# Norms by token halves, and the first slab after a norm multiplied by token halves

**Profiler page.** One profiled execution on the slowest core, in us unless ns is written; L12 is line 12 of the kernel. 1 busy time (PEld: TensorE's weight loads), 2 busy tenths in 40 slices (PEclk: granted clock), 3 DMA queues, 4 the chain that ended last, 5 costly groups with the idle time before them and its releaser, 6 DMA issues.

```text
span 1569.4 us, 24503 instructions
## 1 busy us (share of the span) xinstructions
PE 1543.6 (98%) x9645; PEld 1343.4 (86%) x9645; DVE 1099.9 (70%) x1489; ACT 837.8 (53%) x1120; POOL 19.1 (1%) x42
## 2 busy tenths in 40 slices
PE   8999999999999999999999999999999999999998
PEld 8988978888888889888988888888889888888886
DVE  7999776667665677876676567756677776676566
ACT  7877653344544455666454345534456566454343
POOL 1011000000000000000000000000000000000000
PEclk9999999999999999999999999999999999999999
DMA  8432545557466564524545655465565515545652
GB/s 256 127 108 82 201 135 187 189 189 254 141 195 199 187 207 141 168 75 135 176 147 187 201 200 202 147 203 171 187 207 142 181 62 138 184 135 189 211 188 108
DMA packets 206876, 264.53 MB, mean 169 GB/s; under 512 B 14170, under 2 KB 176340, under 8 KB 206804
## 3 DMA queue, kind: packets, MB, share of 16 engines
q1 hardware_dynamic: 206740, 263.52, 52.4%
q10 hardware_dynamic: 64, 0.02, 0.0%
HBM read 262.47 MB, written 1.05 MB: 168 GB/s over the span
## 4 chain that ended last, share of the span: by engine, by line
PE 94%; DVE 3%; ACT 2%; DMA 0%; issue 0%; DVEq 0%; SPq 0%; ACTq 0%
PE bank L454 46%; PE bank L492 24%; PE bank L496 13%; PE bank L1972 1%; DVE wl L440 1%; PE bank L925 1%; PE bank L1986 1%; PE bank L1352 1%; PE bank L2001 1%; ACT wh L414 1%; DVE norm_small L836 1%; PE bank L772 1%; PE bank L1339 1%; ACT sq L811 0%; PE bank L2095 0%; PE bank L1976 0%
## 5 line engine op out<-in xcount | busy, mean ns | idle before, releaser
L421 DVE TENSOR_TENSOR wl<-raw,wh 128x2048 fp32r<-128x2048 f32 (+1 forms) x227 | 506.7, 2238 | 102.0 <-ACT wh L414 99.2
L414 ACT CAST wh<-raw 128x2048 fp32r<-128x2048 f32 (+1 forms) x234 | 434.9, 1864 | 87.6 <-PE bank L454 86.7
L492 PE MATMUL bank<-u_parts,wh 128*128 128x512 f32 x1664 | 424.1, 392 | 0.9 <-DVE u_parts L888 0.9
L492 PEld LDWEIGHTS bank<-u_parts,wh 128*128 128x128 f32 x1664 | 303.0, 189 | 59.1 <-issue 1.1
L454 PE MATMUL bank<-u_parts,wh 128*128 128x256 f32 (+1 forms) x1344 | 251.6, 288 | 0.9 <-DVE small L2417 0.9
L496 PEld LDWEIGHTS bank<-u_parts,wl 128*128 128x128 f32 x1664 | 231.2, 190 | 15.5
L496 PE MATMUL bank<-u_parts,wl 128*128 128x256 f32 x1664 | 243.2, 282 | 0.0
L454 PEld LDWEIGHTS bank<-u_parts,wh 128*128 128x128 f32 (+1 forms) x1344 | 207.6, 190 | 5.7 <-issue 4.1
L454 PE MATMUL bank<-u_parts,wl 128*128 128x256 f32 (+1 forms) x672 | 189.6, 282 | 0.0
L454 PE MATMUL bank<-wh,hh 128*128 128x512 f32 x440 | 175.3, 398 | 0.0
L454 PE MATMUL bank<-wl,hh 128*128 128x512 f32 x440 | 171.7, 390 | 0.0
(11 more groups left out here) (358 smaller groups left out, 1946.8 us busy)
## 6 DMA issues: line engine op xcount, KB each, us to landing
raw<-ffn_wg SPq DMA_DIRECT2D x44, 1024.0 KB, 5.7
raw<-ffn_wu SPq DMA_DIRECT2D x44, 1024.0 KB, 5.4
raw<-ffn_wd SPq DMA_DIRECT2D x44, 1024.0 KB, 5.0
raw<-w_ff SPq DMA_DIRECT2D x32, 1024.0 KB, 5.2
raw<-w_in SPq DMA_DIRECT2D x28, 1024.0 KB, 5.5
raw<-w_out SPq DMA_DIRECT2D x12, 1024.0 KB, 5.0
raw<-w_gate SPq DMA_DIRECT2D x8, 1024.0 KB, 5.6
raw<-w_in SPq DMA_DIRECT2D x16, 512.0 KB, 5.2
```

The lines of the kernel that those rows point to most:

```text
L414: ins = act.copy(dst, src)
L421: ins = dve.tensor_tensor(dst, src, upper.bitcast(F32), ALU.subtract)
L492: return pe.matmul(two(bank[b + f]), slab_view(wh, slot, KD, WCOLS)[:, k, f * P:(f + 1) * P], u_parts[:, k, :, :], start=k == 0, stop=Fals ...
```

**Starting point.**

- time, median of 3 runs: 1571.31 us (1571.12 to 1571.33)
- time of the profiled execution: 1571.28 us
- its span in the profile: 1569.4 us
- PE (TensorE matmul) busy: 1543.6 us, 98%
- PEld (weight load, overlaps PE) busy: 1343.4 us, 86%
- DVE (VectorE) busy: 1099.9 us, 70%
- ACT (ScalarE) busy: 837.8 us, 53%
- chain that ended last: PE 94%, DVE 3%, ACT 2%
- granted TensorE clock, mean: 0.998 of full speed

**Computes.**

```python
def rmsnorm(x, g):
    xf = x.astype(jnp.float32)
    y = xf * lax.rsqrt(jnp.mean(xf * xf, axis=-1, keepdims=True) + EPS)
    return (y * g.astype(jnp.float32)).astype(x.dtype)
...
        h = h + merged @ w_out[l]
        hid = jax.nn.relu(rmsnorm(h, norm_mlp[l]) @ w_ff1[l])
        h = h + (hid * hid) @ w_ff2[l]
    return rmsnorm(h, norm_final)
...
def layer_norm(x, g, b):
    xf = x.astype(jnp.float32)
    mu = jnp.mean(xf, -1, keepdims=True)
    var = jnp.mean(jnp.square(xf - mu), -1, keepdims=True)
    return ((xf - mu) * lax.rsqrt(var + LN_EPS) * g + b).astype(x.dtype)

def swiglu(x, wg, wu, wd):
    return (jax.nn.silu(x @ wg) * (x @ wu)) @ wd
...
    for l in range(DEPTH_2):
        x = layer_norm(ALPHA * x + 0.5 * swiglu(x, ffn1_wg[l], ffn1_wu[l], ffn1_wd[l]), ln_f1_g[l], ln_f1_b[l])
        mix = token_mixer(x, w_in[l], q_norm_g[l], ...)
        x = layer_norm(ALPHA * x + mix, ln_mix_g[l], ln_mix_b[l])
        x = layer_norm(ALPHA * x + 0.5 * swiglu(x, ffn2_wg[l], ffn2_wu[l], ffn2_wd[l]), ln_f2_g[l], ln_f2_b[l])
    return x
```

**Change tried.** A norm between two layers now goes by token halves. `rows_two` orders the last two slabs of the part before so that the sums of tokens 0 to 127 are complete while the products of tokens 128 to 255 still run. VectorE applies mean, weight, reciprocal root and offset by tokens (`big_out`: two operations of 512 columns for a feature half, one in an RMS norm), with weight and offset spread over the partitions; that result is the residual as well, so `residual` and the scaling by features on ScalarE are gone. TensorE turns one token half at a time (`turn_half`), the first between the last products of the part before, the second between the two halves of the next layer's first slab; `uh` and `ul` are made from the turned bank in blocks of 4 x 128 columns (`round_half`, `big_lower`). That first slab is multiplied for 128 tokens and then for the other 128 (`first_gate`, `first_lin`). The products with zeros at these norms are gone. The last hidden tile of a gated feed-forward is made in two halves. A feature half is now 512 features side by side (`feats`).

```diff
-        def rows_pe(pe, slot, b0, xh, xl, k0, j, last=False):
+        def rows_pe(pe, slot, b0, xh, xl, k0, j):
 
             for tt in range(NTT):
                 pe.wait_ge(seeded, 2 * (j - 1) + tt + 1)
                 for half in range(2):
                     mm = rows_part(pe, slot, b0, xh, xl, k0, tt, half)
-                    if last and tt + half < 2:
-                        mm.then_inc(tok_half, 1)
             mm.then_inc(used[slot], 1)
 
-        def ffn_pe(pe, n0, iters, has_up, ih0, first_ready, j):
+        def rows_two(pe, b0, j, wait_a, wait_b):
+
+            slot_a, *a = wait_a()
+            for half in range(2):
+                rows_part(pe, slot_a, b0, *a, 0, half)
+            slot_b, *b = wait_b()
+            for half in range(2):
+                rows_part(pe, slot_b, b0, *b, 0, half).then_inc(tok_half, 1)
+            for half in range(2):
+                mm = rows_part(pe, slot_a, b0, *a, 1, half)
+            mm.then_inc(used[slot_a], 1)
+            rows_part(pe, slot_b, b0, *b, 1, 0).then_inc(tok_half, 1)
+            if j < J_LAST:
+                turn_half(pe, j, 0)
+            rows_part(pe, slot_b, b0, *b, 1, 1).then_inc(used[slot_b], 1)
+
+        def ffn_pe(pe, n0, iters, has_up, ih0, j):
             per = 3 if has_up else 2
...
+            def first_gate(n, b):
+                slot = pe_slab(pe, n)
+                w, v = slab_view(wh, slot, KD, WCOLS), slab_view(wl, slot, KD, WCOLS)
+                for tt in range(NTT):
+                    c = slice(tt * P, (tt + 1) * P)
+                    if tt == 1:
+                        turn_half(pe, j - 1, 1)
+                    for k in range(KD):
+                        if k % 4 == 0:
+                            pe.wait_ge(norm_out, parts_count(j - 1, tt, k // 4))
                         for f in range(2):
-                            upper(f, k)
-                            mm = lower(f, k)
-                else:
-                    for f in range(2):
-                        for k in range(KD):
-                            upper(f, k)
-                        for k in range(KD):
-                            mm = lower(f, k)
+                            pe.matmul(two(bank[b + f])[:, :, c], w[:, k, f * P:(f + 1) * P], u_parts[:, k, :, c],
+                                      start=tt + k == 0, stop=False, skip_group_check=True)
+                            mm = pe.matmul(bank[b + f][:, c], v[:, k, f * P:(f + 1) * P], uh[:, k, c], start=False,
+                                           stop=k == KD - 1, skip_group_check=True)
                 mm.then_inc(used[slot], 1)
...
-            gate(n0, ready=first_ready)
+                rows_pe(pe, slot, 0, hh, hl, 0, j)
...
+            first_gate(n0, 4)
...
             if has_up:
-                up_half(n1 + 1, 0, 6)
-            if j < J_LAST:
-                down(n1 + per - 1, iters - 2)
-                down(n1 + per, iters - 1, last=True)
-                return
-            slot_a = pe_slab(pe, n1 + per - 1)
-            pe.wait_ge(hid_ready, iters - 2 + ih0 + 1)
-            for tt, half in ((0, 0), (0, 1), (1, 0)):
-                rows_part(pe, slot_a, 0, hh, hl, 0, tt, half)
-            slot_b = pe_slab(pe, n1 + per)
-            pe.wait_ge(hid_ready, iters - 1 + ih0 + 1)
-            for half in range(2):
-                rows_part(pe, slot_b, 0, bh, bl, 0, 0, half).then_inc(tok_half, 1)
-            rows_part(pe, slot_a, 0, hh, hl, 0, 1, 1).then_inc(used[slot_a], 1)
-            rows_part(pe, slot_b, 0, bh, bl, 0, 1, 0).then_inc(tok_half, 1)
-            rows_part(pe, slot_b, 0, bh, bl, 0, 1, 1).then_inc(used[slot_b], 1)
-
-        def ffn_split(eng, do, n0, iters, has_up, epilogue, opening, leave_last=False, then=None):
+                up_half(n1 + 1, 0, 6, by_tile=True)
+            rows_two(pe, 0, j, lambda: last_hidden(n1 + per - 1, iters - 2, hh, hl),
+                     lambda: last_hidden(n1 + per, iters - 1, bh, bl))
+
...
+                if what == "up" and isinstance(i, int) and i == iters - 1:
+                    act.wait_ge(tile_done, gated_net(j) + 1)
+                    act.copy(up_z[:, 0, :], bank[6][:, T:2 * T]).then_inc(tile_half, 1)
+                    act.wait_ge(used[slot], more + u + 1)
+                    act.copy(up_z[:, 1, :], bank[7][:, T:2 * T]).then_inc(up_half_out, 1)
+                    return
...
+                if has_up and isinstance(i, int) and i == iters - 1:
+                    link = lambda ins: chain(dve, dve_n, dve_chain, ins)
+                    dve.wait_ge(ffn_act, i + (ih0 - SLABS1 + 1))
+                    dve.wait_ge(tile_half, gated_net(j) + 1)
+                    link(dve.tensor_tensor(up_z[:, 0, :], up_z[:, 0, :], bank[6][:, 0:T], ALU.add))
+                    link(dve.tensor_tensor(hid[:, 0, :], act_out[:, 0, :], up_z[:, 0, :], ALU.mult))
+                    link(dve.tensor_copy(bh[:, 0, :], hid[:, 0, :]))
+                    dve.tensor_tensor(bl[:, 0, :], hid[:, 0, :], bh[:, 0, :].bitcast(F32), ALU.subtract)
+                    dve.wait_ge(up_half_out, i + (ih0 - SLABS1 + 1))
+                    dve.tensor_tensor(up_z[:, 1, :], up_z[:, 1, :], bank[7][:, 0:T], ALU.add).then_inc(up_sum, 1)
+                    dve.wait_ge(up_sum, i + (ih0 - SLABS1 + 1))
+                    dve.tensor_tensor(hid[:, 1, :], act_out[:, 1, :], up_z[:, 1, :], ALU.mult).then_inc(hid_step, 1)
+                    dve.wait_ge(hid_step, 2 * i + (2 * ih0 + 1))
+                    dve.tensor_copy(bh[:, 1, :], hid[:, 1, :]).then_inc(hid_step, 1)
+                    dve.wait_ge(hid_step, 2 * i + (2 * ih0 + 2))
+                    dve.tensor_tensor(bl[:, 1, :], hid[:, 1, :], bh[:, 1, :].bitcast(F32), ALU.subtract).then_inc(hid_ready, 1)
+                    return
...
-                residual(dve, j - 1, 0)
                 epilogue("up", n0 + 1, 0, 0)
-                residual(dve, j - 1, 1)
...
         def feats(x, half):
...
+        def turn_half(pe, j, tt):
+
+            y = y_tok if j == 1 else res_tok
+            for half in range(2):
+                pe.wait_ge(tok_out, out_count(j, tt, half))
+                for k in range(4 * half, 4 * half + 4):
+                    mm = pe.matmul(bank[2 * tt + half][:, (k % 4) * P:(k % 4 + 1) * P], y[:, tt, k * P:(k + 1) * P],
+                                   ident[:, :], is_transpose=True, start=k % 4 == 0, stop=True, skip_group_check=True)
+                mm.then_inc(turned, 1)
+
+        def big_act(act, j, next_round, eps):
+
+            def round_half(tt):
+                c = slice(tt * P, (tt + 1) * P)
+                for half in range(2):
+                    act.wait_ge(turned, 2 + out_count(j, tt, half))
+                    act.copy(uh[:, 4 * half:4 * half + 4, c],
+                             bank[2 * tt + half].rearrange("p (k t) -> p k t", k=4)).then_inc(norm_h, 1)
...
             act.activation(affine[:, 0, 1:2], quarter[:, 1:2], ACT.Sqrt)
             for tt in range(NTT):
                 act.wait_ge(tok_stats, 2 * j + tt + 1)
                 act.activation(affine[:, tt, 0:1], moments[:, tt, 1:2], ACT.Sqrt,
                                bias=quarter[:, eps:eps + 1]).then_inc(tok_root, 1)
-                if tt == 1 and j > 0:
-                    act.wait_ge(turned_first, j)
-                    scale_tile(0, 0)
-                act.wait_ge(tok_scale, 2 * j + tt + 1)
-                for half in range(2):
-                    if tt == 0:
-                        o, z = feats(y_tok[:, 0, :], half), z_half(j, 0, half)
-                    else:
-                        o, z = feats(y_tok[:, 1, :], 0)[:, half, :], z_half(j, 1, 0)[:, half, :]
-                    if rms:
-                        ins = act.activation(o, z, ACT.Identity, scale=affine[:, tt, 0:1])
-                    else:
-                        ins = act.activation(o, z, ACT.Identity, scale=affine[:, tt, 0:1], bias=affine[:, tt, 1:2])
-                    ins.then_inc(y_act, 1)
-            if j == 1:
-                act.copy(feats(res_tok[:, 0, :], 0), z_half(j, 0, 0)).then_inc(res_copy_act, 1)
-            if meanwhile is not None:
-                meanwhile()
-            for k in range(KD):
-                act.wait_ge(turned, 2 * j + k // 4 + 1)
-                if k >= 4:
-                    act.wait_ge(norm_out, KD * j + k - 3)
-                scale_tile(k, 1 if k == 0 and j > 0 else None)
-            if j == 1:
-                for half in range(2):
-                    act.copy(feats(res_tok[:, 1, :], half), z_half(j, 1, half)).then_inc(res_copy_act, 1)
+                if tt == 0 and j > 1:
+                    act_round(act, next_round)
+                if j == 1:
+                    for half in range(2):
+                        act.wait_ge(tok_out, out_count(j, tt, half))
+                        act.copy(res_tok[:, tt, half * 512:(half + 1) * 512], z_sums(j, tt, half)).then_inc(res_copy_act, 1)
+                round_half(tt)
+                if tt == 0 and j == 1:
```

(235 more changed lines are left out.)

70 lines of the change are left out of this document (22 added, 48 removed).

**Outcome.** The edit hardly moved the run time (+0.31%).

| | before | after |
|---|---|---|
| median, 21 executions each | 1570.9 us (1569.29 to 1571.41) | 1573.0 us (1571.45 to 1584.4) |
| ratio, 95% interval | | 1.0031 [1.0017, 1.0044] |
| span of the profiled execution | 1569.4 us | 1571.0 us |
| PE busy | 1543.6 us | 1544.9 us |
| DVE busy | 1099.9 us | 1082.0 us |

The changed kernel is slower by 0.31%, between 0.17 and 0.44%. The medians differ by 2.1 us and the means by 4.8 (1570.6 and 1575.5): 10 of the 21 took 1574 to 1584 us, with a mean granted clock of 0.991 to 0.997; the quickest nine, at 0.999, took 1571.5 to 1572.0 us.

What follows compares the result with a forecast made beforehand. The prediction took TensorE to bound the kernel almost everywhere (98% busy). Five gains of about 0.9 us, two losses of about 3.0 and a 0.9 us wait summed to +2 us, less a little; it put forward 1572.0 us, range 1562.0 to 1577.0.

Steps and rivals of the forecast that it cites:

- The price of a half-width product: First slab behind each norm: a 128-column slot should cost 0.11 us, rather than half the 0.119 us of 256 columns.
- The loss at w_in: At the two norms before w_in: 4.9 + 2.8 - 4.7, about 3.0 us lost each.
- The gain at the feed-forwards: At the five other norms: 5.5 - 1.75 - 1.05 - 1.8, about 0.9 us gained each.
- The wait before the second half: After the second half's transposes TensorE still waits for ScalarE's rounding and VectorE's lower part, some 1.05 us.
- The wait at the end of the first feed-forward: There TensorE needs its hidden tile 2.7 us earlier and waits about 0.9 us.
- No change that counts: Whole kernel: the terms sum to +2 us, less a little at the output; chance of the same time 0.39.

**Why the forecast came near, and where it missed.**

**Main cause.** The change closes a gap of about 5 us in TensorE's work at each of seven norms, down to two groups of transposes and a wait of 0.79 to 0.96 us, and pays with more products. Take the stretch from the first product of the last two slabs ahead of a norm (four, with `w_out`) to the end of the first slab behind it (the second, ahead of `w_in`). At four of the five norms ahead of a feed-forward it is 0.8 to 0.93 us shorter; at the fifth, behind the first feed-forward, a gain of 0.6 us is more than spent on a new wait of 1.32 us; at the two ahead of `w_in` it is 3.2 us longer each, 30.25 instead of 27.03 us. With 0.4 us won at the output, and apart from the clock and the start, the kernel is 3.2 us longer. With the slab of `w_in` multiplied whole again the two stretches fell to 28.87 us and the quickest execution from 1571.54 to 1568.86 us on the same chip; the median stayed (1572.05 and 1571.98 us), as eight of the eleven executions with the whole slab had a clock of 0.997.

**The price of a half-width product: right.** The forecast took 0.11 us for a product of 128 columns, against 0.119 us for one of 256, because one with 128 weight columns and only 30 moving ones already took 0.108. The trace has 48 of them in 5.30 us, 0.110 each. Halving the weight columns alone brought the slot (the time from one product's start to the next) to 0.06 us, and the record of a weight load from 0.192 to 0.135 us, so by all signs the loading of the weights sets it. The Trainium skill, "TensorE: Matmul & The Clock Gate", section "LDWEIGHTS (loading the stationary operand)", says that a weight load takes time by its columns, whatever the depth; by its formula the estimate is 107 ns for 128 columns. The 0.110 us with 128 columns and the 0.06 us with 64 agree with it; the depth was 128 in both.

**The loss at w_in: right, 3.0 us forecast, 3.2 measured.** All three products of a weight tile are 256 columns wide there and all double: 96 slots of 0.110 instead of 48 of 0.119 us, 4.9 us more.

**The gain at the feed-forwards: right, 0.9 us forecast, 0.8 to 0.93 measured at four of five.** Here a pair is one product of 512 columns, upper and lower parts together, and one of 256; halved, the first is still 256 wide and only the second falls to 128. A pair of halves takes 0.23 us, so the slab grows by 1.8 us and not by 4.9. That the halving itself is what pays was shown by multiplying these five slabs whole: each stretch grew by 1.7 to 1.95 us and the quickest execution took 1580.93 us.

**The wait before the second half: right.** Forecast 1.05 us, measured 0.79 to 0.96.

**The wait at the end of the first feed-forward: the term was too small.** Forecast 0.9 us, measured 1.32. The hidden tile now has to be ready 2.7 us sooner, behind two row groups instead of four; the 0.9 us come out if VectorE's work stays where it stood before. It came 0.4 us later: the change also put the load of the norm's weight ahead of the last slab's, which was issued 0.4 us later for it and took 8.28 us to land, against 7.01 before. That the one load is why the other landed late was not tested by itself.

**"No change that counts": missed by a little.** The ratio's interval, 1.0017 to 1.0044, lies above 1: a small loss clear of the noise. The forecast summed its terms to +2 us and called that no change that counts, where the stretches and the output came to +3.2: 0.45 us more at `w_in`, 0.4 in the wait of the first feed-forward, 0.35 less gain at the feed-forwards. The time put forward, 1572.0 us, does not even carry the +2; it lies 0.7 us above the 1571.31 us of the first measurement.

**The clock: left out, and the near hit is partly luck.** The sum holds for one granted clock, and the clock moved. On one chip the quickest of 27 executions of the kernel before took 1568.10 us (clock 1.0) and the quickest of 11 of the changed one 1571.54 (0.999): 3.4 us apart, as the stretches say. But 26 of the 27 had a clock of 0.996 to 0.998, and the median of the 27 was 1570.90 us; six of the 11 stayed at 0.999, and the median of the 11 was 1572.05, only 1.15 us more. So the 2.1 us between the medians of the 21 executions each are not the +2 of the sum. At the upper end the changed kernel loses more: its mean clock went down to 0.991 and its times up to 1584.4 us, where before the change all 21 lay within 2.1 us. Between the two sets of 21 the means differ by 4.8 us, between the 27 and the 11 by 2.9, so the clock made the loss larger in one comparison and smaller in the other.

In a repeat of the changed kernel one execution of 1576.17 us was profiled. TensorE, busy with the second half of the slab of `w_in` at the third norm, fell to 1.2 GHz for 10.24 us and lost 4.7 us; ahead of it lay 5.3 us of half-width products, a wait of 0.96 us and 2.2 us more of half-width products. A kernel with whole slabs at the feed-forwards, but halves at `w_in`, shows the same fall in the same place. With the slab of `w_in` whole no execution of eleven lost more than 3.62 us against its quickest, where two of eleven of the changed kernel on the same chip lost 4.6 and 4.8. But eight of the eleven with the whole slab still lost 2.9 us or more, so the whole slab does not keep the clock up. With products with zeros in the wait, but the half-width products left, three of eleven lost 4.1 to 4.3 us.

**What stays open.** The run with zeros in the waits lost its time elsewhere, 6.83 and 3.41 us at 1.2 GHz at the end of the rotation of the query heads, a place where a fall of 3.4 us is also found in profiles of the kernel before and of the changed one. The half-width slab of `w_in` is thus one place of the falls and not the only one. Whether the half-width products or the wait between them bring the fall there, and why a given execution falls at one place and not at the other, is not shown. No execution above 1577 us was profiled for the changed kernel, so where those lost their time is not known.

**What to carry to other kernels.**

Splitting a product over its moving columns to start sooner doubles the weight loads: price the halves by the slot of a product with the same weight columns, not by the columns that move. Split where a wide product stays wide after the split, and leave whole, or split otherwise, a slab in which every product drops to the width at which loading sets the slot. Before a difference of medians is set against a forecast, read the granted clock of each execution on both sides: compare the executions at one clock for the schedule, and the spread for the clock.

**What the runs showed of the hardware.**

With 128 fp32r weight columns a product of 128 moving columns took 0.110 us and one of 256 columns 0.119 us; with 64 weight columns and 128 moving ones it took 0.06 us. At the lower level of the clock products of 128 and of 256 moving columns both took 0.213 us. TensorE counted as busy throughout (10.00 of 10 us) while its granted clock was 0.61 in the stretch with the fall; the busy share alone shows nothing of it.
